# The sum B22 + B12 of the output projection, added in the ring of weights by GpSimd's queue, with some loads and the gating of the heads rearranged

**Trace summary.** How to read it: one execution, slowest core, us unless ns; L and a number is a source line. 1 busy time by engine, 2 the same in 40 slices (tenths; PEclk the granted TensorE clock), 3 DMA queues, 4 the chain that set the end, 5 groups by cost and what they waited for, 6 DMA issues and landing times. The chain is left out here.

```text
span 2972.3 us, 56374 instructions
## 1 busy us (share of the span) xinstructions
PE 2835.5 (95%) x21443; PEld 2638.3 (89%) x21443; DVE 1936.2 (65%) x2865; ACT 1087.1 (37%) x1793; POOL 1262.6 (42%) x1234
## 2 busy tenths in 40 slices
PE   5979999999999999999999999899999999999997
PEld 4848999999999999999999999788876789977886
DVE  4597788777777667776776643376644564557767
ACT  5233232322222343232333434475432221244544
POOL 3164666753334455555545454242134263301205
PEclk8999999999999999999999999999999999999999
DMA  9943556555556578888999976783479979668887
GB/s 348 354 165 124 173 180 185 185 161 174 162 174 177 164 238 190 208 204 201 223 245 249 243 195 154 228 251 90 122 222 306 301 236 290 190 231 248 260 267 197
DMA packets 447774, 632.92 MB, mean 213 GB/s; under 512 B 40413, under 2 KB 307357, under 8 KB 446127
## 3 DMA queue, kind: packets, MB, share of 16 engines
q1 hardware_dynamic: 401800, 483.56, 51.9%
q0 software_dynamic: 38608, 121.81, 19.0%
q10 hardware_dynamic: 7200, 25.53, 2.2%
HBM read 463.54 MB, written 202.38 MB: 224 GB/s over the span
## 5 line engine op out<-in xcount | busy, mean ns | idle before, releaser
L3497 PE MATMUL banks<-h_hi,wc_lo 128*128 128x272 f32 x4256 | 1227.9, 289 | 0.0
L3497 PEld LDWEIGHTS banks<-h_hi,wc_lo 128*128 128x128 f32 x4256 | 801.8, 188 | 0.0
L3495 PE MATMUL banks<-h_hi 128*128 128x272 f32 x2432 | 704.3, 290 | 20.7 <-DVE col L3297 16.0
L3496 PE MATMUL banks<-h_lo,h_hi 128*128 128x272 f32 x2432 | 702.1, 289 | 0.0
L3495 PE MATMUL banks<-h_hi,wc_hi 128*128 128x272 f32 x1824 | 526.5, 289 | 0.7 <-DVE mod_t L3368 0.7
L3496 PE MATMUL banks<-h_lo,wc_hi 128*128 128x272 f32 x1824 | 526.4, 289 | 0.0
L3495 PEld LDWEIGHTS banks<-h_hi 128*128 128x128 f32 x2432 | 459.5, 189 | 24.4 <-DVE wc_lo L3280 15.3
L3496 PEld LDWEIGHTS banks<-h_lo,h_hi 128*128 128x128 f32 x2432 | 460.8, 189 | 0.0
L3133 ACT COPY col<-banks 128x544 f32<-128x544 f32 x304 | 186.5, 614 | 659.4 <-PE banks L3497 620.7
L3280 DVE TENSOR_TENSOR wc_lo<-xn_t,h_hi 128x512 fp32r<-128x512 f32 x228 | 188.6, 854 | 250.1 <-ACT h_hi L3110 249.2
L3495 PEld LDWEIGHTS banks<-h_hi,wc_hi 128*128 128x128 f32 x1824 | 343.3, 188 | 4.3 <-issue 4.1
(11 more groups left out here) (366 smaller groups left out, 5571.6 us busy)
## 6 DMA issues: line engine op xcount, KB each, us to landing
raw<-in_w_in SPq DMA_DIRECT2D x76, 1024.0 KB, 6.8
scratch_proj<-col SPq DMA_DIRECT2D x78, 544.0 KB, 3.2
ada_w<-in_w_ada SPq DMA_DIRECT2D x16, 2048.0 KB, 14.0
w_ring<-in_w_out SPq DMA_DIRECT2D x24, 1024.0 KB, 7.3
col<-scratch_proj POOLq DMA_DIRECT2D x44, 544.0 KB, 8.0
scratch_proj<-col ACTq DMA_DIRECT2D x42, 544.0 KB, 4.1
scratch_proj<-col POOLq DMA_DIRECT2D x32, 544.0 KB, 5.8
gate_w<-in_w_ada SPq DMA_DIRECT2D x16, 1024.0 KB, 5.9
```

Of the source, the lines that this page charges most:

```text
L3495: nc.tensor.matmul(dst, hi[:, j, :], high, start=(fresh and j == 0), stop=False, skip_group_check=True)
L3496: nc.tensor.matmul(dst, hi[:, j, :], low, start=False, stop=False, skip_group_check=True)
L3497: mm = nc.tensor.matmul(dst, lo[:, j, :], high, start=False, stop=(j == KB - 1), skip_group_check=True)
```

**Timings so far.**

- time, median of 3 runs: 2968.72 us (2963.17 to 2970.8)
- the profiled execution: 2973.85 us, span 2972.3 us
- TensorE matmul busy: 2835.5 us, 95% of the span
- VectorE, ScalarE, GpSimd busy: 1936.2, 1087.1, 1262.6 us
- TensorE idle waiting for o_lo (L2265 <- L1907): 3.6 us, once
- TensorE idle at L2674 <- L2412 (output projection): 5.8 us in 4 waits, the longest 3.8 us
- TensorE idle waiting for a DMA or VectorE in 330 to 1500 us: 10.3 us in 10 waits, the longest 2.2 us
- granted TensorE clock, 2610 to 2628, 2640 to 2650, 2650 to 2680 us: 1.00, 0.76, 1.00

**Reference program.**

```python
def branch_out(o_a, o_b, z_a, z_b, g_a, g_b, w_pa, w_pb, w_out):
    u_a = (o_a * jax.nn.silu(z_a)) @ w_pa
    u_b = (o_b * jax.nn.silu(z_b)) @ w_pb
    return (jax.nn.sigmoid(g_a) * u_a + jax.nn.sigmoid(g_b) * u_b) @ w_out
...
xp = xp + gate * branch_out(o_a, o_b, z_a, z_b, g_a, g_b, w_pa[l], w_pb[l], w_out[l])
```

**Change tried.** The block V3 = B22 + B12 is no longer prepared in scratch: 48 pieces are left in place of 64, and fewer steps of the input projection hold two. In each unit the ring gets block 22 by SyncE's queue, then GpSimd's queue adds block 12 onto it in the slot (1 MB, an accumulating DMA), and ScalarE's split of that block waits for the addition.

Other edits: ScalarE takes the high part of group 0 of the heads at the beginning of the last sequence's work, not at its end; group 2 is multiplied and split in two halves; VectorE lowers group 1 before the last rows of attention; g_row and gate_p (1 MB each, broadcast) are loaded within the output projection (unit 2 and unit 0) and not ahead of its first ring loads; the samples' second half is loaded and split one product earlier; GpSimd's gating of a y block is two instructions.

```diff
@@ -519,8 +519,8 @@
-        V_PIECES = 64
-        V_STEPS_AT = [*range(4, 16), *range(20, 28), *sorted([*range(30, 36)] * 2), *range(PAIRS + 3, PAIRS + 35)]
+        V_PIECES = 48
+        V_STEPS_AT = [*range(4, 16), *range(20, 28), *range(30, 36), *(PAIRS + 3 + i * 32 // 22 for i in range(22))]
         assert len(V_STEPS_AT) == V_PIECES and V_STEPS_AT[-1] < STEPS - 1
@@ -536,12 +536,12 @@
                    scr["merged"][0:4, :, 5 * P - SMP:9 * P - SMP], scr["merged"][4:8, :, 5 * P - SMP:9 * P - SMP],
-                   *flat_blocks(scr["score"], 0, 3), *flat_blocks(scr["resid"], 64 * D, 8)]
-        V_ORDER = [(h, g, name) for h in range(2) for g in range(2) for name in ("V1", "V3", "V2", "V4")]
+                   *flat_blocks(scr["score"], 0, 3), *flat_blocks(scr["resid"], 64 * D, 4)]
+        V_ORDER = [(h, g, name) for h in range(2) for g in range(2) for name in ("V1", "V2", "V4")]
         v_block = lambda h, g, name: V_HOMES[V_ORDER.index((h, g, name))]
...
         for h, g, name in V_ORDER:
-            start, more = {"V1": ("11", "12"), "V3": ("22", "12"), "V2": ("22", "V1"), "V4": ("21", "V2")}[name]
+            start, more = {"V1": ("11", "12"), "V2": ("22", "V1"), "V4": ("21", "V2")}[name]
             blocks = [v_block(h, g, x) if x[0] == "V" else w_block(h, g, x) for x in (name, start, more)]
@@ -1552,6 +1552,8 @@
                     keys_out(b + 1, BY_ACT[0:2])
+                if last:
+                    higher_o(act, 0, 0)
                 act.wait_ge(nma_set, b + 1)
@@ -1565,8 +1567,6 @@
                 nc.scalar.copy(pb_t[0:SMP, PAGES, :], banks[0:SMP, 4, 0:SMP]).then_inc(pb_out, 1)
-                if last:
-                    higher_o(act, 0, 0)
@@ -1822,6 +1822,7 @@
         LEFT = ("S1", "A11", "A12", "S4", "S2", "S3", "A22")
+        V3_AT = RIGHT.index("V3")
         FRESH = (True, True, True, False, False, False, False)
@@ -1869,6 +1870,7 @@
         v_gated, V_GATED0 = e_out, 1
+        V_ADDED0 = 16 * V_PIECES
         smp_added, SMP_ADDED0 = added[1][1], 16 * PAIRS // 2
@@ -1902,13 +1904,22 @@
+        def parts_of(ch, g):
+
+            if (ch, g) == (0, 2):
+                return (slice(0, 2), 3), (slice(2, 4), 4)
+            return ((slice(0, 4), g + 1 if ch == 0 else 5 + g),)
+
         def lower_o(dve, ch, g):
-            dve.wait_ge(o_hi_set, O_HI_SET0 + 3 * ch + g + 1)
-            nc.vector.tensor_tensor(o_lo[ch][g][:], o_raw[ch][g][:], o_hi[ch][g][:], ALU.subtract).then_inc(o_lo_set, 1)
+            for ks, no in parts_of(ch, g):
+                dve.wait_ge(o_hi_set, O_HI_SET0 + no)
+                nc.vector.tensor_tensor(o_lo[ch][g][:, ks], o_raw[ch][g][:, ks], o_hi[ch][g][:, ks], ALU.subtract)\
+                    .then_inc(o_lo_set, 1)
         def higher_o(act, ch, g):
-            act.wait_ge(og_set, OG_SET0 + 3 * ch + g + 1)
-            nc.scalar.copy(o_hi[ch][g][:], o_raw[ch][g][:]).then_inc(o_hi_set, 1)
+            for ks, no in parts_of(ch, g):
+                act.wait_ge(og_set, OG_SET0 + no)
+                nc.scalar.copy(o_hi[ch][g][:, ks], o_raw[ch][g][:, ks]).then_inc(o_hi_set, 1)
@@ -1921,8 +1932,18 @@
             _, h, g = of_unit(s)
-            src = v_block(h, g, RIGHT[n]) if RIGHT[n][0] == "V" else w_block(h, g, RIGHT[n])
+            name = "22" if n == V3_AT else RIGHT[n]
+            src = v_block(h, g, name) if name[0] == "V" else w_block(h, g, name)
             sp.dma_start(w_raw_at[w % SLOTS][:], src.rearrange("j p n -> p j n")).then_inc(w_in_landed[w % SLOTS], 16)
+
+        def add_in_ring(pool, s):
+
+            _, h, g = of_unit(s)
+            w = 7 * s + V3_AT
+            pool.wait_ge(w_in_landed[w % SLOTS], W_IN0[w % SLOTS] + 16 * (w // SLOTS + 1))
+            need(pool, v_added, 16 * s, V_ADDED0)
+            pool.dma_start(w_raw_at[w % SLOTS][:], w_block(h, g, "12").rearrange("j p n -> p j n"), accum_op=ALU.add)\
+                .then_inc(v_added, 16)
@@ -1998,8 +2019,6 @@
                 sp.wait_ge(sums_stored[par], SUMS_STORED0 + 16 * 8)
-            sp.dma_start(g_row[:], ins["g_final"].rearrange("(o n) -> o n", o=1).to_broadcast([P, D])).then_inc(small_in, 16)
-            sp.dma_start(gate_p[:], scr["resid"][NB:NB + 1, :].to_broadcast([P, D])).then_inc(gate_moved, 16)
@@ -2030,13 +2049,18 @@
                     next_left(s, n)
+                    if s == 0 and n == 4:
+                        sp.dma_start(gate_p[:], scr["resid"][NB:NB + 1, :].to_broadcast([P, D])).then_inc(gate_moved, 16)
+                    if s == 2 and n == 2:
+                        sp.dma_start(g_row[:], ins["g_final"].rearrange("(o n) -> o n", o=1).to_broadcast([P, D]))\
+                            .then_inc(small_in, 16)
                     if s == 1 and n == 2:
...
                         store_rows(0)
-                    if s == 5 and n == 4:
+                    if s == 5 and n == 3:
                         load_smp(1)
@@ -2069,7 +2093,8 @@
                     nc.gpsimd.tensor_tensor(raw[:, :, np_:], o_s[:, 4 * g:4 * g + 4], z[:, :, np_:], ALU.mult)
-                nc.gpsimd.tensor_tensor(raw[:, :, 0:np_], raw[:, :, 0:np_], z[:, :, 0:np_], ALU.mult).then_inc(og_set, 1)
+                for ks, _ in parts_of(ch, g):
+                    nc.gpsimd.tensor_tensor(raw[:, ks, 0:np_], raw[:, ks, 0:np_], z[:, ks, 0:np_], ALU.mult).then_inc(og_set, 1)
@@ -2105,9 +2130,10 @@
                     pool.wait_ge(gate_moved, GATE_MOVED0 + 48)
-                gate = gate_p[:, None, g * (D // 2) + c0:g * (D // 2) + c0 + NW].to_broadcast([P, 2, NW])
-                nc.gpsimd.tensor_tensor(block, block, gate, ALU.mult).then_inc(y_gated, 1)
-                counts["gated"] += 1
+                gate = gate_p[:, g * (D // 2) + c0:g * (D // 2) + c0 + NW]
+                for t in range(2):
+                    nc.gpsimd.tensor_tensor(block[:, t], block[:, t], gate, ALU.mult).then_inc(y_gated, 1)
+                counts["gated"] += 2
@@ -2150,6 +2176,8 @@
                 for n in range(7):
+                    if n == V3_AT - 2:
+                        add_in_ring(pool, s)
                     if n == 0 and s and of_unit(s - 1)[1]:
@@ -2197,8 +2225,9 @@
                 if n == 0:
-                    for g in (1, 2):
-                        higher_o(act, 0, g)
+                    higher_o(act, 0, 1)
+                if n == 1:
+                    higher_o(act, 0, 2)
                 if n in (2, 3):
@@ -2240,9 +2269,9 @@
                 if n == 0:
+                    lower_o(dve, 0, 1)
                     rows_out(dve, NB - 1)
-                    for g in (1, 2):
-                        lower_o(dve, 0, g)
+                    lower_o(dve, 0, 2)
                 if n == 1:
@@ -2286,7 +2315,7 @@
                 three_passes(banks[:, 2 * par + 1, 0:CW], par, range(KA, KO), 0, 0, CW,
-                             (lambda k: pe.wait_ge(o_lo_set, O_LO_SET0 + k // 4 + 1)) if isinstance(c, int) and c == 0 else None)\
+                             (lambda k: pe.wait_ge(o_lo_set, O_LO_SET0 + k // 4 + 1 + (k >= 10))) if isinstance(c, int) and c == 0 else None)\
                     .then_inc(prod_done, 1)
@@ -2315,7 +2344,7 @@
                     first(4 * r + u, u)
-            pe.wait_ge(o_lo_set, O_LO_SET0 + 6)
+            pe.wait_ge(o_lo_set, O_LO_SET0 + 7)
             for c in range(4):
@@ -2327,6 +2356,8 @@
             act.wait_ge(w_in_landed[w % SLOTS], W_IN0[w % SLOTS] + 16 * (w // SLOTS + 1))
+            if w % 7 == V3_AT:
+                act.wait_ge(v_added, V_ADDED0 + 16 * (w // 7 + 1))
             if w < 2:
@@ -2483,7 +2514,7 @@
                         smp_high(act, 0)
-                    if s == 5 and n == 6:
+                    if s == 5 and n == 5:
                         smp_high(act, 1)
```

**Predicted.** The prediction took TensorE to bound the kernel and summed its standstills: -5.5 - 1.5 - 1 + 5.5 + 3, about 0, so 2969 us, no change beyond 0.3%, with a range from 2956 to 2984 us.

**Effect.** Run time went up by 0.57%.

| | time, us | ratio to the kernel before, 95% interval |
|---|---|---|
| before | 2970.03 (2963.17 to 2977.32, 8 runs) | |
| changed | 2985.4 (2982.39 to 2989.38, 8 runs) | 1.0057 [1.0044, 1.0071] |

The change makes the kernel slower by about 0.6%. The profiled executions have spans of 2972.3 us before and 2987.9 us after, 15.6 us more.

The account below looks back on a forecast made before the run.

Parts of the forecast that it names:

- the size of the addition: Ring, units 1 to 3: 7.3 us for the load and about 11 for the addition, 18.5 in all, just at the edge.
- nothing for units 4 to 7: Output projection, units 4 to 7: the samples' products give slack for the ring's additions, so 0 us.
- unit 0 was put at +5.5 us: Ring, unit 0: block lands some 4 us earlier without the broadcasts, then the addition follows; net +5.5 us.
- units 1 to 3 were put at +3: Ring, units 1 to 3: load and addition just at the edge of the lead, about +3 us for the three.
- The merge: Start of the merge: halves and group 1's earlier low part let TensorE's matmuls run through, about -5.5 us.
- The samples' earlier load: Samples' load, issued earlier: a gain of about -1 us.
- The pieces that leave the input projection: Input projection: 16 pieces fewer; few of TensorE's 10.3 us of waits can be due to them, about -1.5 us.
- The prediction's slow case: Ring, units 0 to 3: additions land in 16 us, each unit stalls by 6 us, about 2988 us; chance of slower 0.27.

**Why the prediction was wrong.**

The forecast was 2969 us, no change beyond 0.3%, with a range up to 2984 us; the kernel takes 2985.4 us and is slower by 0.57% (0.44 to 0.71%).

**The main cause.** V3 = B22 + B12, the sixth of a unit's seven blocks of weights, is made in the ring by a load and then an accumulating DMA, and ScalarE can split the block only after both. The addition takes 12.3 us in the median (12.9, 14.0 and 15.4 us where TensorE stood for it in the first four units), the load 5.5 to 6.2 us before it. In units 1 to 3 the load is issued only some 17.5 us before the split is due, and in unit 0 about 5.8 us (with V3 in scratch). With V3 prepared in scratch and every other edit kept, the kernel takes 2954.5 us (ratio 0.9951 to the kernel before), so the addition in the ring, in place of in scratch, costs about 31 us. With the additions of the first four units sent to a part of SBUF that nobody reads, by transfers of the same size and rows, and none in the last four, it takes 2955.1 us; with the same four in the ring and waited for, 2976.2 us. So in units 0 to 3 it is the wait and not the traffic, and the wait costs 21 us. Leaving the additions out of units 4 to 7 alone gives back some 10 us; whether wait or traffic costs them there was not tried.

**First step that failed: the size of the addition.** The forecast put the addition at about 11 us (1.2 us to issue and 10 us to land, as the additions of x to y), with the load 18.5 us of need against 18.7 us of time, "just at the edge". The 10 us of those rows already begin at the issue, so the 1.2 us were counted twice and the medians came to 17.3 us. Measured from the issue too, the additions into the ring took 12.9 to 15.4 us where TensorE stood in the first four units, and load and addition together 20.0 us in unit 1 and 22.0 us in unit 3. Against V3 in scratch each that came late cost the stage more than TensorE stood: 14.9 us for 12.87 in unit 0, 2.3 for 2.14 in unit 1 and 5.2 for 2.81 in unit 3. In units 0 and 3 the next matmuls ran 0.43 us apart in place of 0.23; in unit 0 the mean granted clock was 0.85 from 2636 to 2664 us. In unit 2 the addition came in time (9.5 us) and cost 0.1 us. A sum of medians that just reaches the lead leaves no room for the slower landings.

**Second step that failed: nothing for units 4 to 7.** The forecast took the samples' products as slack enough there. They did cover units 4 and 5 (the lag goes from 13.4 to 13.2 us). In unit 6 the load itself landed 16.24 us after its issue, behind 16 loads of gate rows; with the addition behind it the split came late, TensorE stood 3.37 us, and the unit lost 2.1 us where it gains 1.1 to 1.2 us without an addition. The load at that place took 18.4 us in the kernel before too, where 23.8 us lay between its issue and the split: the forecast had looked at the ring's lead and not at what else is in the queue. The rest of the 10 us stays open. TensorE's 3.06 us in unit 7 were for another block's split, behind ScalarE's wait for the sample rows of x, and the kernel without any addition has 2.75 us of the same.

**The terms.** Against the kernel before, counted from the first split of the stage, in the profiled execution: unit 0 was put at +5.5 us and came to +7.9 at the first split of unit 1; units 1 to 3 were put at +3 and came to +5.5 (7.9 to 13.4); units 4 to 7 were put at 0 and came to +9.1 (13.4 to 22.5 at the end). Which miss is the largest depends on the execution: the kernel with the gating in one instruction, which has the same additions, came to 9.3, 13.6 and 5.7 us. Without additions in units 4 to 7 the last of these is -0.6 to 2.4 us, in four kernels.

**A hidden netting.** The +5.5 us of unit 0 was a sum of a gain and a loss. Before, that block's load waited behind two broadcasts and TensorE stood 3.83 us; with V3 in scratch and the broadcasts moved, the stage is 7.0 us shorter by unit 1. The change gives this back and 7.9 us more, so the addition costs 14.9 us in this unit.

**Steps that held, or stay open.** The merge, by halving the third group's gating and reordering the first two: forecast -5.5 us, measured -6.3 (282.7 us from its first matmul to the first split of the output projection before, 276.5 after). It does not come out the same in each execution: the profile with V3 in scratch still shows TensorE 3.14 us for the low part there, and 279.8 us. The samples' earlier load: forecast -1, and with V3 in scratch the lead grows from 9.6 to 10.8 us at that place. The pieces that leave the input projection: forecast -1.5; with the addition left out and the pieces gone the median went from 2954.5 to 2949.9 us, with overlapping intervals, so their price stays open. GpSimd's gating in two instructions is not the cause: in one instruction again the kernel takes 2987.1 us.

**The other side that was named.** The prediction's slow case (additions of 16 us, each of units 0 to 3 late, about 2988 us) is close in time and in the size of the late additions. But three of the four units stalled, most of it in unit 0, and some 10 us came in the last four units, where it had nothing.

**Two transfers in series.** In unit 0 the load took 5.70 us, the addition 12.93 us behind it, and the split came 0.07 us after that. The Trainium skill's page "DMA: Bandwidth & Descriptors", section "Rules for kernel authors", says that an accumulating DMA reads its destination and writes it later, that nothing holds the bytes in between, and that one waits for the semaphore of the earlier DMA. The trace shows the addition issued 0.3 us after the load has landed; no run here leaves that wait out. The additions took 12.3 us in the median beside other transfers. The same page of the Trainium skill, section "Anatomy of one DMA", gives for a DMA issued by GpSimd 2.0 us and the bytes by 436 GB/s, an estimate of 4.4 us for 1 MB. These accumulating ones took nearly three times as long, and the measurement decides.

**What to carry to other kernels.**

Moving an addition off a preparation stage and into the transfer that feeds the bottleneck makes two latencies in series out of one; compare their sum, with the slower tail of the landings and not the median, to the lead that the ring gives. Work that was prepared long ahead may be nearly free where it is: here the kernel with 16 pieces in the input projection took 4.6 us more by the medians than the one without them and without the addition, not clear of the spread, and the addition in the ring cost 31. A load that is late but has slack, as the 18.4 us before, turns into a standstill when a second transfer is put behind it. Where a change bundles edits, cost each bundle by itself: the rest of this one is worth 13.6 us (ratio 0.9951) without the part that it was named for.

**What the runs showed of the hardware.**

An accumulating DMA of 1 MB into SBUF with rows of 2 KB took 12.3 us in the median of eight. The four in the first units took 13.4 us, and 14.1 us with their destination in a part that nobody reads. Plain loads of 1 MB into the ring by SyncE's queue took 6.9 us. The same amount added onto scratch DRAM, in a form that left 16224 packets under 512 B in place of 3929, took 35.5 us, and plain loads beside it 18.9 us in place of 6.9; that kernel took 3040.3 us.

Two multiplications of 128 x 512 on GpSimd took 4.59 us together in the median, one of 128 x 1024 in their place 2.41 us. Why is not known; the time of the kernel was the same with either.
